# Load order and bias products at the beginning of a two-block transformer kernel

### What is the reference?

```python
hn = rms_norm(h, attn_norm[0])                       # h = x
qkv = hn @ a_w_qkv + a_b_qkv                         # keys, values, queries
bias = rel_table[t5_bucket(dist)]                    # one bias per head and distance
s = einsum(q, k) + bias                              # window of 128, then softmax with sinks
h = h + (softmax(s) @ v) @ a_w_o + a_b_o
h = h + swiglu(rms_norm(h, ffn_norm[0]))
...                                                  # the second attention layer, then two more mixers
```

### What was edited?

SyncE issues unit 0 first, without waiting for the constants, then the table and the selector, both halves of x, units 1 and 2, and then the broadcast rows, which ScalarE issued before. ScalarE makes one small copy as soon as the constants are there, rounds unit 0 without waiting for the columns, rounds only unit 1 after the scaled inputs, and rounds unit 2 after the squares, ahead of the copies of the bias rows. TensorE makes 16 constant products, the four bias products and 5 constant products ahead of the keys.

```diff
--- before.py
+++ after.py
@@ -347,10 +347,6 @@
 
         @block.sync
         def _(sp):
-            sp.wait_ge(consts, 1)
-            sp.dma_start(gen[0:32, 0:HEADS], rel).then_inc(rel_in, 16)
-            sp.dma_start(gen[0:33, 16:16 + BIAS_COLS], onehot).then_inc(rel_in, 16)
-
             def load(slot, unit):
                 sp.dma_start(raw[:, slot, :], weights[unit]).then_inc(raw_in[slot], 16)
 
@@ -401,11 +397,17 @@
                 sp.dma_start(b_pc[b], pcT[:, bass.ds(i * 4 + 2 * b, 2), :]).then_inc(tq_in[b], 16)
                 load_queries(b, qB[:, i * 2 + b, :])
 
+            load_one(0)
+            sp.wait_ge(consts, 1)
+            sp.dma_start(gen[0:32, 0:HEADS], rel).then_inc(rel_in, 16)
+            sp.dma_start(gen[0:33, 16:16 + BIAS_COLS], onehot).then_inc(rel_in, 16)
             for n in range(2):
-                load_one(n)
                 sp.dma_start(hT[:, 4 * n:4 * n + 4, :],
                              xT.rearrange("(j p) t -> p j t", p=P)[:, 4 * n:4 * n + 4, :]).then_inc(x_in[n], 16)
-            load_units(2, A_O + RING)
+            load_one(1)
+            load_one(2)
+            sp.dma_start(rowp[:, :], rows.partition_broadcast(P)).then_inc(rows_in, 16)
+            load_units(3, A_O + RING)
             sp.wait_ge(bias_stored, 48)
             for b in range(2):
                 load_a(b, 0)
@@ -608,10 +610,10 @@
                     if n < NORM_FINAL and j == 0:
                         dst = bank[7][:, :]
                     act.activation(dst, hT[:, j, :], ACT.Square).then_inc(sq_ready, 1)
-                if between is not None:
-                    between()
                 for u in held:
                     split_hi(u)
+                    if u == held[0] and between is not None:
+                        between()
                 act.wait_ge(sq_used, 8 * n + 8)
                 if n == NORM_FINAL:
                     act.activation(std_col[:, :], bank[7][:, 0:NB], ACT.Sqrt, bias=eps[:, 0:1]).then_inc(std_ready, 1)
@@ -677,14 +679,13 @@
                 out_inputs(u0 + 2 * FC, FC, MID_FFN[n], n == 1)
 
             act.dma_start(colp[:, :], cols).then_inc(cols_in, 16)
-            act.dma_start(rowp[:, :], rows.partition_broadcast(P)).then_inc(rows_in, 16)
+            act.wait_ge(consts, 6)
+            act.activation(credit[:, 11:12], eps[:, 0:1], ACT.Copy)
+
+            split_hi(0)
             act.wait_ge(cols_in, 16)
-            act.wait_ge(consts, 6)
-
-            split_hi(0)
             scaled_hi("attn0", 0)
-            for u in range(1, AHEAD):
-                split_hi(u)
+            split_hi(1)
 
             brow = gen[0:HEADS, 2048:2048 + BIAS_COLS]
 
@@ -697,7 +698,7 @@
                 act.wait_ge(brow_copied, 4)
                 act.dma_start(bias_row, brow).then_inc(bias_stored, 16)
 
-            squares(0, (A_K + AHEAD,), bias_rows)
+            squares(0, (2, A_K + AHEAD), bias_rows)
             split_hi(A_V + AHEAD)
             act.wait_ge(bias_stored, 16)
             act.dma_start(bias_a, bass.AP(bias_row.tensor, 127, [[BIAS_COLS, HEADS], [-1, P], [1, 256]])
@@ -1196,12 +1197,14 @@
                 project_out(u0 + 2 * FC, FC, XK_FFN[n], [4, 5, 6, 7], up_free, 2 + FC * (n + 1), n == 1)
 
 
+            pe.wait_ge(consts, 6)
+            keep_running(bank[2], 16)
             pe.wait_ge(rel_in, 32)
             for n in range(4):
                 w = BIAS_COLS // 4
                 pe.matmul(bank[3 + n][0:HEADS, 0:w], gen[0:33, 0:HEADS], gen[0:33, 16 + w * n:16 + w * n + w],
                           start=True, stop=True).then_inc(brow_mm, 1)
-            pe.wait_ge(consts, 6)
+            keep_running(bank[2], 5)
             project(A_K, bank[0][:, :], norm=0)
             project(A_V, bank[1][:, :])
             mean_square(0)
```

### Where does the old version spend its time?

How to read it: one execution, slowest core, us unless ns; L and a number is a source line. 1 busy time by engine, 2 the same in 40 slices (tenths; PEclk the granted TensorE clock), 3 DMA queues, 4 the chain that set the end, 5 groups by cost and what they waited for, 6 DMA issues and landing times.

```text
span 1955.5 us, 29486 instructions
## 1 busy us (share of the span) xinstructions
PE 1927.1 (99%) x9814; PEld 1624.0 (83%) x9814; DVE 1028.9 (53%) x2325; ACT 828.1 (42%) x1527; POOL 788.2 (40%) x390
## 2 busy tenths in 40 slices
PE   8999999999999999999999999999999999999997
PEld 6898888888888899988888888888888888888886
DVE  5554656221364777546562444666216566666645
ACT  4664222222353777552222223422222356666623
POOL 4533544444354111135444443444544332433441
PEclk9999999999999999999999999999999999999999
DMA  8533554332234113135543232333323221212221
GB/s 258 171 111 100 197 183 159 104 99 96 95 122 129 39 51 88 38 98 201 179 164 107 97 97 86 109 97 97 103 96 98 75 87 46 84 54 75 67 84 43
DMA packets 70020, 209.52 MB, mean 107 GB/s; under 512 B 9739, under 2 KB 15115, under 8 KB 69948
## 3 DMA queue, kind: packets, MB, share of 16 engines
q1 hardware_dynamic: 57724, 174.72, 27.9%
q10 hardware_dynamic: 12224, 33.85, 5.3%
HBM read 196.90 MB, written 8.49 MB: 105 GB/s over the span
## 4 chain that ended last, share of the span: by engine, by line
PE 94%; DVE 2%; ACT 1%; DMA 1%; issue 1%; POOL 1%; SPq 0%; DVEq 0%; ACTq 0%; POOLq 0%
PE bank L1035 24%; PE bank L1037 24%; PE bank L1036 24%; PE bank L1405 4%; PE bank L1385 2%; PE bank L1354 2%; PE bank L1594 2%; PE bank L1613 2%; PE bank L1461 1%; PE bank L1253 1%; PE bank L1605 1%; PE bank L1466 1%; PE bank L1241 1%; PE bank L1401 1%; PE bank L1230 1%
## 5 line engine op out<-in xcount | busy, mean ns | idle before, releaser
L471 POOL TENSOR_TENSOR wsp<-raw,wsp 128x1024 fp32r<-128x1024 f32 (+2 forms) x291 | 703.4, 2423 | 921.5 <-ACT wsp L584 917.1
L1035 PE MATMUL bank<-xs,wsp 128*128 128x512 f32 x1304 | 514.2, 394 | 1.4 <-DVE xs L1683 1.4
L584 ACT ACTIVATE wsp<-raw 128x1024 fp32r<-128x1024 f32 (+2 forms) x294 | 302.5, 1037 | 502.9 <-PE bank L1037 473.5
L1037 PE MATMUL bank<-xs,wsp 128*128 128x512 f32 x1304 | 508.4, 390 | 0.0
L1036 PE MATMUL bank<-xs,wsp 128*128 128x512 f32 x1304 | 508.2, 390 | 0.0
L1035 PEld LDWEIGHTS bank<-xs,wsp 128*128 128x128 f32 x1304 | 245.3, 188 | 53.2 <-issue 3.7
L1037 PEld LDWEIGHTS bank<-xs,wsp 128*128 128x128 f32 x1304 | 245.2, 188 | 52.0
L1036 PEld LDWEIGHTS bank<-xs,wsp 128*128 128x128 f32 x1304 | 245.4, 188 | 49.8 <-issue 1.0
L1035 PE MATMUL bank<-gsp,wsp 128*128 128x512 f32 x512 | 200.0, 391 | 0.4 <-DVE gsp L2296 0.4
L1037 PE MATMUL bank<-gsp,wsp 128*128 128x512 f32 x512 | 199.3, 389 | 0.0
L1036 PE MATMUL bank<-gsp,wsp 128*128 128x512 f32 x512 | 199.2, 389 | 0.0
(11 more groups left out here) (325 smaller groups left out, 2743.1 us busy)
## 6 DMA issues: line engine op xcount, KB each, us to landing
raw<-weights SPq DMA_DIRECT2D x294, 512.0 KB, 3.5
gen<-ada ACTq DMA_DIRECT2D x48, 512.0 KB, 3.5
tmp<-mid SPq DMA_DIRECT2D x64, 128.0 KB, 2.9
bias_b<-bias_row ACTq DMA_DIRECT2D x1, 4096.0 KB, 35.4
mid<-bias_b SPq DMA_DIRECT2D x8, 512.0 KB, 4.0
hT<-xT SPq DMA_DIRECT2D x2, 1024.0 KB, 9.4
bias_a<-bias_row ACTq DMA_DIRECT2D x1, 2048.0 KB, 17.8
mid<-bias_a SPq DMA_DIRECT2D x8, 256.0 KB, 2.8
```

The costliest lines, as they stand in the source:

```text
L471: pool.tensor_tensor(wsp[:, slot, 1, 0:w], raw[:, slot, 0:w], wsp[:, slot, 0, 0:w].bitcast(F32), ALU.subtract).then_inc(w_ready, 1)
L584: act.activation(wsp[:, u % RING, 0, 0:w], raw[:, u % RING, 0:w], ACT.Copy).then_inc(hi_done, 1)
L1035: pe.matmul(dst, w[0], x[0], start=first, stop=False)
L1037: return pe.matmul(dst, w[1], x[0], start=False, stop=last)
```

### How fast was the old version?

| what | before |
|---|---|
| median of three runs | 1958.94 us |
| profiled execution: its time, its span | 1957.34 us, 1955.5 us |
| TensorE busy | 1927.1 us, 99% of the span |
| VectorE, ScalarE, GpSimd busy | 53%, 42%, 40% |
| one weight split on ScalarE, on GpSimd | 1037 ns, 2423 ns (means) |
| starts of the key products near 15 us, of the value products near 25 us | 0.43 us apart, 0.23 us apart |

### What did the forecast say?

TensorE was taken as the bound, at 99% of the span. Values starting near 16.9 us gained 3.4 us, of which 3.2 us was taken: predicted 1955.7 us, range 1953.6 to 1959.8 us.

### Faster or slower?

The kernel needs nearly the same time, 0.14% less.

The changed kernel takes 1955.94 us (median of 21 runs) against 1958.38 us of the kernel before in the same rounds (21 runs). The ratio is 0.9986, with a 95% interval of 0.998 to 0.9992: 2.7 us less, with 1.6 to 3.9 us in the interval. One of the 21 runs of the changed kernel took 2766.2 us at a mean granted clock of 0.651, and the ratio leaves it out.

A forecast was written before the change was run, and what follows sets the result against it.

The forecast's parts named there:

- an earlier start of the values reaches the end: Whole kernel: TensorE fills 99% of the span and nothing later waits longer; 3.2 us taken as the gain.
- The clock was forecast to rise near 6 us: TensorE's start: products begin at 2.2 us; with the rise, 16 constants, bias and 5 constants end near 11.3 us.
- the keys to run at full clock: Key projection on TensorE, after the constant and bias products: 24 × 0.23 = 5.5 us at full clock.
- The step that failed: Input transfer at the start: x's halves land at about 7.5 and 10 us, the first at 10.3 us before.
- queues that move 400 GB/s: Input loads at the start: queues already move 400 GB/s while the first half of x takes 8.02 us from issue.
- the scaling: ScalarE's scaling of x, ahead of split 1: ends near 12.7 us.
- the split of unit 1: GpSimd's split of weight unit 1, ahead of the values: ends near 16.1 us, 1.0 plus 2.4 us after the scaling.
- The table load: ScalarE at the start: its 1.28 us table load leaves the path.
- VectorE's eight steps on x: VectorE at the start: eight steps of 0.83 us each, ending near 15 us.
- The way to the slower side: Clock low throughout the constants: keys held until 16.9 us, values until 22.4 us, kernel 1961.0 us; slower 0.06.
- a term half as large: Start of the value projection: near 16.9 us, 3.4 us gained.

### Why was the prediction right, and where it was wrong?

The forecast was 1955.7 us, 3.2 us less than before, most likely within 0.2%; the kernel took 1955.94 us against 1958.38 us, a ratio of 0.9986 (0.998 to 0.9992). The time came out, but several terms on the way to it did not.

The main cause of the gain is that the value projection starts earlier: at 18.79 and 18.94 us in two profiled executions with the change, and at 20.36, 21.04 and 20.88 us in three without, 1.9 us earlier in the mean. That start is measured; that it makes up the gain in time is inferred, as below. The values start when the later of two things has ended, the key products on TensorE and the split of weight unit 1 on GpSimd. In the kernel before both ended within 0.1 us of each other (20.34 and 20.28 us), and within 0.3 us in two more executions, so both had to move. With the new order of loads and of ScalarE's work alone the split was ready at 19.49 us, but the keys, at half clock until 18.7 us in that execution, held the values until 21.06 us, and the kernel took 1957.19 us (ratio 1.0, 0.9991 to 1.0009). With the constant products alone the values started at 20.56 us and it took 1957.0 us (ratio 0.9994, 0.9985 to 1.0003). Together the keys ended at 17.57 and the split at 18.73 us.

- That an earlier start of the values reaches the end because TensorE is the bottleneck held up to the attention: the lead of 1.57 us between the first two profiles is 1.57 us at the first score product, near 70 us. Behind it the scatter is larger than the gain: from that product to the end of the span two executions with the change took 1882.5 and 1884.8 us, and three without took 1884.1, 1884.0 and 1889.4 us.
- The clock was forecast to rise near 6 us and the keys to run at full clock from about 11.3 us. They ran at full clock, 0.23 us a product, from 12.03 and 12.00 us in the two executions. That part held for the kernel as it is, but it is less sure than the forecast had it. With the broadcast rows loaded first again, with the bias products made twice, or with 13 more constant products, the clock fell to half during or right after the bias products, though TensorE never paused, and the values started at 19.98, 22.18 and 22.93 us. That two of two executions of the changed kernel kept it may be luck.
- The step that failed is the arrival of x. Its halves were forecast at 7.5 and 10 us, and were there at 10.1 and 12.7 us. The forecast leaned on queues that move 400 GB/s; they gave 189 GB/s from 4 to 6 us and 297 from 6 to 8, and had moved 1.6 MB by 8 us, no more than before. At 410 GB/s from there the 1.87 MB up to the first half's end would have been moved by 8.8 us (an estimate); it landed at 10.1 us, with about 0.5 MB of later loads moved beside it. So the scaling ended at 15.3 us in place of 12.7, the split of unit 1 at 18.73 us in place of 16.1, and TensorE waited 1.06 us for it. The gain at the values' start was 1.57 us between the profiles (1.9 us in the mean) and not 3.4.
- What the load order did bring is the second half of x: it no longer comes behind unit 1. ScalarE's wait of 1.43 us in the middle of the scaling is gone, and with weight unit 1 put back between the halves it is 1.39 us again and the values start at 20.18 us.
- The table load was counted as leaving the path, and was never on it. Unit 0 was rounded by 10.04 us in the kernel before and x came at 10.3 us; with the change unit 0 is rounded by 5.7 us and ScalarE idles 4.39 us until x lands.
- VectorE's eight steps on x were taken at 0.83 us each, from 6.64 us for all eight. One of those eight lasted 1.86 us and the median one 0.74; with the change they went 0.67 us apart (5.39 / 8). With the change TensorE did not wait for them, so this cost the forecast nothing.
- The way to the slower side, half clock through the constant and the bias products and on through the keys, did not occur: the bias products took 2.9 us, the price at full clock, in all seven profiled executions with constant products ahead of them.

Why the total was nearly right with a term half as large is only partly settled, and in part it is luck. The forecast started from 1958.94 us, 0.56 us above what the kernel before then took, which hides some of the gain that was missing. The measured gain, 2.7 us, has 1.6 to 3.9 us in its interval, and the 1.9 us of the values' start lie within it. The rest may be scatter: waits for splits near 578 us, where a weight unit can land late, cost TensorE 2.3, 1.1 and 1.9 us in three executions of the kernel before and 1.1 us in two of the changed one, and half-clock stretches near 650 us and at the start of the attention come and go between executions. Whether the change makes the late unit near 578 us rarer stays open. Against a simple account stands the kernel with 13 more constant products, whose values started 2.2 us later than before in the profiled execution and whose times were not longer (ratio 0.9992, 0.9982 to 1.0002). That execution was the slowest of ten, so it may not stand for the others, but that was not seen.

### What carries over to other kernels?

Where a stage starts at the later of two chains that end together, shortening either alone gives little: price both ends, and expect the gain of the smaller move. Keep a load that is needed later behind the input that everything waits for, even when it is only 0.5 MB. Take the first microseconds of the queues from the row of those microseconds, not from a full one further on, and do not count a load as landed when its bytes and those ahead of it would have been moved. Do not let one profiled execution stand for a kernel whose clock changes from one execution to the next.

### What did the runs show that was not expected?

TensorE's clock can fall without a pause. With 29 constant products of 128x128 ahead of them the four bias products ran from 11.76 to 14.7 us without a gap, and the granted clock was 0.80 in the 2 us from 14 us and 0.50 in the next; with the bias products doubled it was 0.50 right after them. With the change itself, twice, and with unit 1 put back between the halves of x, the clock stayed at full through one such stretch and the keys, so the stretch alone does not decide it, and what does is not shown. In the kernel before, 5.67 us of bias products from 6.11 us did not raise the clock: the key products behind them were 0.43 us apart. After 16 constant products the bias products ran at full clock each time. The Trainium skill ("TensorE: Matmul & The Clock Gate", Part 1, the HAM clock gate, and its section on oscillation) says that activity releases the clock and that a pause takes it away, and that the number of products made at half clock differs from run to run. The trace agrees on the release and on the variation (the same 16 constant products took 5.54 to 6.74 us), and differs on the pause: in three kernels the clock fell while TensorE was busy.

Where no change of the clock has been recorded yet, the granted clock of the windows reads 1.00 also at half speed: the kernel before shows 1.00 at 14 to 16 us, with products 0.43 us apart. At the beginning of a trace the distance between starts tells the clock, not the column.
